# One block for norm, keys, attention and states: transposed tokens, attention with queries on partitions, sums by VectorE scans

### What is the reference?

```python
def rmsnorm(x, w):
    xf = x.astype(jnp.float32)
    y = xf * lax.rsqrt(jnp.mean(xf * xf, axis=-1, keepdims=True) + EPS)
    return (y * w.astype(jnp.float32)).astype(x.dtype)
...
    def block(args):
        q_blk, blk = args
        q_pos = blk * SB_BLOCK + jnp.arange(SB_BLOCK)
        z = jnp.einsum('bqhd,bkhd->bhqk', q_blk, kf) * scale
        before = key_pos[None, :] < q_pos[:, None]
        log_beta = jax.nn.log_sigmoid(z)
        log_rest = jnp.where(before, jax.nn.log_sigmoid(-z), 0.0)
        tail = lax.cumsum(log_rest, axis=3, reverse=True) - log_rest
        a = jnp.exp(jnp.where(before, log_beta + tail, NEG_BIG))
        return jnp.einsum('bhqk,bkhd->bqhd', a, vf)

...
    f_logit = f_raw.astype(f32).reshape(Bsz, S, HG_HEADS, HG_DK)
    f = lb + (1.0 - lb) * jax.nn.sigmoid(f_logit)
    log_f = jnp.log(jnp.maximum(f, HG_F_FLOOR))
    key = (1.0 - lb) * jax.nn.sigmoid(-f_logit)
    q = jax.nn.silu(q_raw.astype(f32)).reshape(Bsz, S, HG_HEADS, HG_DK) * (HG_DK ** -0.5)
...
    def step(state, inp):
        qc, kc, vc, gc = inp
        b = jnp.cumsum(gc, axis=2)
        diff = b[:, :, :, None, :] - b[:, :, None, :, :]
        decay = jnp.exp(jnp.where(causal[:, :, None], diff, NEG_BIG))
        scores = jnp.einsum('bhtk,bhtsk,bhsk->bhts', qc, decay, kc)
        o = jnp.einsum('bhts,bhsv->bhtv', scores, vc) + jnp.einsum('bhtk,bhkv->bhtv', qc * jnp.exp(b), state)
        b_last = b[:, :, -1, :]
        new_state = jnp.exp(b_last)[..., None] * state + jnp.einsum('bhsk,bhsv->bhkv', kc * jnp.exp(b_last[:, :, None, :] - b), vc)
        return new_state, o

...
def hybrid_mixer(h, lb, w_in, hg_norm_w, conv_w, conv_b, dt_bias, a_log, d_skip, ssd_norm_w,
                 w_branch_sb, w_branch_hg, w_branch_ssd, w_out):
    Bsz, S, _ = h.shape
    proj = h @ w_in
    points = [int(p) for p in np.cumsum(IN_SIZES)[:-1]]
    (sb_q, sb_k, sb_v, hg_f, hg_q, hg_i, hg_g, ssd_z, ssd_xbc, ssd_dt,
     gate_sb, gate_hg, gate_ssd) = jnp.split(proj, points, axis=-1)
    heads = lambda t: t.reshape(Bsz, S, SB_HEADS, SB_HEAD_DIM)
    y_sb = stick_breaking_attention(heads(sb_q), heads(sb_k), heads(sb_v))
    y_hg = hgrn2_mixer(hg_q, hg_f, hg_i, hg_g, lb, hg_norm_w)
    y_ssd = ssd_mixer(ssd_z, ssd_xbc, ssd_dt, conv_w, conv_b, dt_bias, a_log, d_skip, ssd_norm_w)
    merged = (jax.nn.sigmoid(gate_sb) * (y_sb @ w_branch_sb)
              + jax.nn.sigmoid(gate_hg) * (y_hg @ w_branch_hg)
              + jax.nn.sigmoid(gate_ssd) * (y_ssd @ w_branch_ssd))
    return merged @ w_out
...
        h = rmsnorm(x, norm1_w[l])
        x = x + hybrid_mixer(h, lower_bounds[l], w_in[l], hg_norm_w[l], ssd_conv_w[l], ssd_conv_b[l],
                             ssd_dt_bias[l], ssd_a_log[l], ssd_d[l], ssd_norm_w[l],
                             w_branch_sb[l], w_branch_hg[l], w_branch_ssd[l], w_out[l])
        h = rmsnorm(x, norm2_w[l])
        x = x + peer_ffn(h, peer_w_q[l], peer_sub_keys[l], peer_u[l], peer_v[l])
    return rmsnorm(x, final_norm_w)


```

### What does the change do?

One function takes the place of the first two stages. The tokens arrive transposed (xT, made on the host) straight in hT; the norm weight and the inverse norm are applied in place. Sums of squares go over the partitions by a matmul with ones. The keys of the first 256 columns are multiplied ahead of the inverse norm, as each chunk of features arrives, and scaled afterwards. Attention has queries on partitions and 512 keys in the free dimension, two heads a unit: a VectorE scan, backwards, gives the tail sums, and the weights are transposed by TensorE ahead of the product with the values. The forget gates are projected with features on partitions, summed by scans, the core's own tokens included, and the decayed keys are transposed for the state product. The first two of the SSD projections move from the third stage to the end of this block, and the third stage no longer makes the own gates. All weights are packed on the host so that each load is contiguous per partition.

```diff
-def norm_and_keys(nc, core, a, prefix, own, hT, kT, v, qT):
...
+def prefix_and_attention(nc, core, a, prefix, own, hT, kT, v, qT, ysbT, bounds, v_own, dt_raw, state, b_own, key_own, raw):
...
+        early = [(c, half) for c in range(2) for half in range(2)]
+        rest = [(c, half) for half in (1, 0) for c in (2, 3)]
+        units = [(hp, half) for half in (1, 0) for hp in range(PAIRS)]
+        pieces = [("v", u, b) for half in (1, 0) for u in range(2) for b in reversed(range(4 * half, 4 * half + 4))]
+        pieces += [("i", u, b) for u in range(2) for b in reversed(range(TB))]
+        V_LATE, V_ALL = 8, 16
+        STEPS, START, LAG = len(pieces) // 2, 2, 2
+        gates = [(c, half) for c in range(HG_HEADS) for half in (1, 0)]
...
         def _(sp):
-            for r, b in enumerate(order):
-
-                if r >= RING:
-                    sp.wait_ge(normed, r - RING + 1)
-                sp.dma_start(xt[:, r % RING, :], xv[:, b, :]).then_inc(x_in[r % RING], 16)
-                if r == 0:
...
+        def _(pe):
+            def first_keys(k):
+                pe.wait_ge(scaled, k + 1)
+                for n, (c, half) in enumerate(early):
+                    last = nc.tensor.matmul(pz[:, n, :], prefix.columns(U_K, k, slice(c * P, (c + 1) * P)), hT[:, k, half * HALF:(half + 1) * HALF],
+                                            start=k == 0, stop=k == KC - 1)
+                last.then_inc(first_step, 1)
+
+            def token_sums():
+                pe.wait_ge(ones_set, 1)
+                pe.wait_ge(added, KC - 1)
+                for half in range(2):
+                    last = nc.tensor.matmul(pa[:, half, :], ones[:, :], square_sum[:, half * HALF:(half + 1) * HALF], start=True, stop=True)
+                last.then_inc(sum_done, 1)
+
+            def keys(n):
+                c, half = rest[n]
+                bank = (pt[:, :], py[:, :], pz[:, 0, :], pz[:, 1, :])[n]
+                if n >= 2:
+                    pe.wait_ge(first_taken, n - 1)
+                for k in range(KC):
...
+                pe.wait_ge(log_done, 1)
+                w = own.view("q")
+                for c in range(4):
+                    for k in range(KC):
+                        last = nc.tensor.matmul(pa[:, 0, c * P:(c + 1) * P], w[:, k, c * P:(c + 1) * P], hT[:, k, OWN], start=k == 0, stop=k == KC - 1)
+                last.then_inc(kq_done, 1)
...
+            def logits(s):
+                hp, half = units[s]
+                if s == 0:
+                    pe.wait_ge(first_taken, len(early))
+                    pe.wait_ge(kq_taken, len(rest) + 1)
+                if s >= 2:
+                    pe.wait_ge(arg_done, s - 1)
+                banks = pz[:, 2 * (s % 2):2 * (s % 2) + 2, :]
+                for j in range(2):
+                    rows = slice(j * SB_DIM, (j + 1) * SB_DIM)
+                    last = nc.tensor.matmul(banks[:, j, :], qT[rows, hp, :], kT[rows, hp, half * HALF:(half + 1) * HALF], start=True, stop=True)
+                if half == 1:
+                    for j in range(2):
+                        last = nc.tensor.matmul(banks[:, j, LAST:HALF], core.const("ident"), core.const("causal_bias"), start=False, stop=True, skip_group_check=True)
+                last.then_inc(z_done, 1)
+
+            def turn(s, j):
+                pe.wait_ge(weights_done, s + 1)
+                if 2 * s + j:
+                    pe.wait_ge(turn_taken, 2 * s + j)
+                for b in range(4):
+                    last = nc.tensor.transpose(pt[:, b * P:(b + 1) * P], sums[:, s % 2, j, b * P:(b + 1) * P], core.const("ident"))
+                last.then_inc(turned, 1)
+
+            def apply(s):
+                hp, half = units[s]
+                pe.wait_ge(turn_taken, 2 * s + 2)
+                pe.wait_ge(piece_taken, V_LATE if half else V_ALL)
+                for b in reversed(range(4)):
+                    for j in range(2):
+                        head = 2 * hp + j
+                        last = nc.tensor.matmul(py[j * SB_DIM:(j + 1) * SB_DIM, hp * P:(hp + 1) * P], v[:, 4 * half + b, head * SB_DIM:(head + 1) * SB_DIM], aT[:, s % 2, j, b, :],
+                                                start=s == 0 and b == 3, stop=half == 0 and b == 0, skip_group_check=True)
+                last.then_inc(y_done, 1)
+
+            def gate_logits(n):
+                c, half = gates[n]
+                unit = U_F + c // 2
+                prefix.wait_loaded(pe, unit)
+                if n < 2:
+                    pe.wait_ge(piece_taken, len(pieces) - 1 + n)
+                else:
+                    pe.wait_ge(plus_exp, n - 1)
+                for k in range(KC):
+                    last = nc.tensor.matmul(pa[:, (n + 1) % 2, :], prefix.columns(unit, k, slice((c % 2) * P, (c % 2 + 1) * P)), hT[:, k, half * HALF:(half + 1) * HALF],
+                                            start=k == 0, stop=k == KC - 1)
+                last.then_inc(f_done, 1)
+
...
+                if n == 0:
+                    pe.wait_ge(y_taken, 1)
+                pe.wait_ge(kd_taken, n + 1)
+                for i, b in enumerate(blocks_of(half)):
+                    last = nc.tensor.matmul(pstate[:, c * HG_DIM:(c + 1) * HG_DIM], kdT[:, n % 2, i * P:(i + 1) * P], vhg[:, b, c * HG_DIM:(c + 1) * HG_DIM],
+                                            start=n == 0 and i == 0, stop=half == 0 and i == 3, skip_group_check=True)
+                last.then_inc(state_done, 1)
+
...
+            prefix.wait_loaded(pe, U_K)
+            for k in range(KC):
+                first_keys(k)
+                if k == KC - 3:
+                    token_sums()
+            prefix.wait_loaded(pe, U_K + 1)
+            for n in range(len(rest)):
+                keys(n)
+            queries()
+            pe.wait_ge(consts_in, 16)
+            for t in range(STEPS):
+                s = t - START - LAG
+                if START <= t < START + SCORED:
+                    logits(t - START)
+                if 0 <= s < SCORED:
+                    turn(s, 0)
+                piece(2 * t)
+                if 0 <= s < SCORED:
+                    turn(s, 1)
+                piece(2 * t + 1)
+                if 0 <= s < SCORED:
+                    apply(s)
+            for n in range(G + KD_LAG):
+                if n >= KD_LAG:
+                    turn_keys(n - KD_LAG)
+                if n < G:
+                    gate_logits(n)
+                elif n < G + 2:
+                    project_x(n - G)
+                if n >= KD_LAG:
+                    states(n - KD_LAG)
...
-            nc.scalar.preload_act_table_set(SQRT)
+            nc.scalar.preload_act_table_set(LOG_EXP)
+            for k in range(KC):
+                act.wait_ge(x_in[k], 16)
+                if k >= 3:
+                    act.wait_ge(added, k - 2)
+                nc.scalar.activation(square_sum if k == 0 else squares[:, k % 2, :], hT[:, k, :], ACT.Square).then_inc(squared, 1)
...
+            def signs(n):
+                bank = pa[:, (n + 1) % 2, :]
+                act.wait_ge(f_done, n + 1)
+                if n >= 2:
+                    act.wait_ge(logf_done, n - 1)
+                if n >= 3:
+                    act.wait_ge(kd_done, n - 2)
+                up, down = e1[:, n % 2, :], e2[:, n % 3, :]
+                nc.scalar.activation(up, bank, ACT.Exp, scale=-1.0)
+                nc.scalar.activation(down, bank, ACT.Exp).then_inc(plus_exp, 1)
+                act.wait_ge(plus_exp, n + 1)
+                nc.scalar.activation(up, up, ACT.Ln, bias=1.0)
+                nc.scalar.activation(down, down, ACT.Ln, bias=1.0).then_inc(plus_ln, 1)
+                act.wait_ge(plus_ln, n + 1)
+                nc.scalar.activation(up, up, ACT.Exp, scale=-1.0)
+                nc.scalar.activation(down, down, ACT.Exp, scale=-1.0).then_inc(sig_done, 1)
...
-            for r in range(TB):
-                dve.wait_ge(std_done, r + 1)
-                nc.vector.reciprocal(stat[:, 2, r:r + 1], stat[:, 1, r:r + 1]).then_inc(rstd_done, 1)
-                dve.wait_ge(rstd_done, r + 1)
-
-                if r >= 2:
-                    dve.wait_ge(turned_done, r - 1)
-                nc.vector.scalar_tensor_tensor(xn[:, r % 2, :], xt[:, r % RING, :], stat[:, 2, r:r + 1], wrow[:, :], ALU.mult, ALU.mult).then_inc(normed, 1)
...
+            def scan(s):
+                hp, half = units[s]
+                dve.wait_ge(softened, s + 1)
+                if s >= 2:
+                    dve.wait_ge(turned, 2 * (s - 1))
+                for j in range(2):
+                    head = 2 * hp + j
+                    initial = 0.0 if half else carry[:, head:head + 1]
+                    nc.vector.tensor_tensor_scan(sums[:, s % 2, j, ::-1], one.broadcast_to([P, HALF]), mag[:, s % 2, j, ::-1], initial, ALU.mult, ALU.add).then_inc(scanned, 1)
+                dve.wait_ge(scanned, 2 * s + 2)
+                if half:
```

(140 more changed lines are left out.)

621 lines of the change are left out of this document (215 added, 406 removed).

### What does the profiler show before the change?

One profiled execution on the slowest core, in us unless ns is written; L12 is line 12 of the kernel. 1 busy time (PEld: TensorE's weight loads), 2 busy tenths in 40 slices (PEclk: granted clock), 3 DMA queues, 4 the chain that ended last, 5 costly groups with the idle time before them and its releaser, 6 DMA issues. The chain is left out here.

```text
span 1062.2 us, 8488 instructions; the slowest of 8 cores (1046.3 to 1062.2 us)
## 1 busy us (share of the span) xinstructions
PE 834.6 (79%) x2950; PEld 500.2 (47%) x2950; DVE 396.5 (37%) x881; ACT 269.1 (25%) x638; POOL 339.6 (32%) x333
## 2 busy tenths in 40 slices
PE   4999989998998899979887815876666648666766
PEld 3456878886776744545433804322222213222222
DVE  3100022224434347531121205754645436545332
ACT  5210013335455524332301101321212112212111
POOL 0000001102333202410000244467667556657650
PEclk9999998999999999989989956898898878889898
DMA  9722210110000230025687599699999999999992
GB/s 267 237 83 77 41 49 1 40 40 1 23 18 1 70 130 1 0 80 172 239 261 238 172 306 287 195 317 329 326 326 318 326 326 322 335 328 319 328 325 115
DMA packets 71945, 195.65 MB, mean 184 GB/s; under 512 B 7392, under 2 KB 18784, under 8 KB 71776
## 3 DMA queue, kind: packets, MB, share of 16 engines
q0 software_dynamic: 36864, 134.23, 39.0%
q1 hardware_dynamic: 35040, 60.89, 18.1%
HBM read 194.58 MB, written 0.52 MB: 184 GB/s over the span
## 5 line engine op out<-in xcount | busy, mean ns | idle before, releaser
L1430 PE MATMUL pe_po<-pe_v_rows,pe_diagonal 128*128 128x512 f32 x512 | 268.2, 679 | 118.4 <-issue 85.4
L1430 PEld LDWEIGHTS pe_po<-pe_v_rows,pe_diagonal 128*128 128x128 f32 x512 | 107.7, 218 | 278.2 <-issue 261.3
L1567 DVE CUSTOM_DVE_ANT_0 hT<-pe_u_rows,hT 128x1024 f32<-128x1024 f32 x128 | 151.8, 1223 | 142.2 <-issue 94.0
L1605 POOL DMA_INDIRECT pe_u_rows<-u_dram,pe_experts x128 | 133.4, 1042 | 179.0 <-DVE pe_experts L1551 119.2
L1605 POOL DMA_INDIRECT pe_v_rows<-v_dram,pe_experts x128 | 130.7, 1021 | 106.5 <-remote 58.0
L408 PE MATMUL at_pf<-prefix_w,hT 128*128 128x256 f32 (+1 forms) x480 | 114.8, 394 | 0.3 <-ACT v_own L487 0.3
L408 PEld LDWEIGHTS at_pf<-prefix_w,hT 128*128 128x128 f32 x480 | 92.7, 196 | 16.3 <-issue 0.7
L607 POOL TENSOR_TENSOR at_soft_parts<-at_mag,at_soft_parts 128x512 fp32r<-128x512 f32 x16 | 20.4, 1276 | 247.1 <-DVE at_soft_parts L591 247.1
L1457 ACT ACTIVATE pe_gelu<-pe_dots 128x2 f32<-128x2 f32 x64 | 13.0, 203 | 263.6 <-issue 143.6
L738 PE MATMUL hg_px<-hT,prefix_w 128*128 128x512 f32 x160 | 70.3, 592 | 0.0
L1401 PE MATMUL pe_pq<-hT,own_w 128*128 128x128 f32 x256 | 35.7, 297 | 30.2 <-issue 25.6
(11 more groups left out here) (281 smaller groups left out, 924.1 us busy)
## 6 DMA issues: line engine op xcount, KB each, us to landing
own_w<-w_in_dram SPq DMA_DIRECT2D x10, 2048.0 KB
prefix_w<-w_in_dram SPq DMA_DIRECT2D x11, 1024.0 KB, 6.8
own_w<-peer_w_q_dram SPq DMA_DIRECT2D x4, 2048.0 KB
own_w<-branch_w_dram SPq DMA_DIRECT2D x3, 2048.0 KB
nk_x<-x_dram SPq DMA_DIRECT2D x8, 512.0 KB, 9.0
own_w<-w_out_dram SPq DMA_DIRECT2D x2, 2048.0 KB
pe_u_rows<-u_dram,pe_experts POOLq DMA_INDIRECT x128
pe_v_rows<-v_dram,pe_experts POOLq DMA_INDIRECT x128, 17.6
```

The costliest lines, as they stand in the source:

```text
L1430: last = nc.tensor.matmul(po[half][:, :], diagonal[:, g % DIAGONALS, x, :], v_rows[:, g % V_RING, x, half * HALF:(half + 1) * HALF], start ...
L1567: nc.vector.tensor_tensor_reduce(products[:, j % 2, :], u_rows[:, g % U_RING, x, :], h2, op0=ALU.mult, op1=ALU.add, scale=1.0, scalar=0.0, ...
L1605: pool.indirect_dma_start(rows[:, x, :], None, table, bass.IndirectOffsetOnAxis(ap=experts[:, j:j + 1], axis=0)).then_inc(arrived, 16)
```

### What were the times without the change?

| | |
|---|---|
| median of 3 runs | 1059.59 us (1055.77 to 1094.35) |
| profiled execution | 1062.2 us on its slowest core (1046.3 to 1062.2 over the cores) |
| busy over the span | TensorE 834.6 us, VectorE 396.5, ScalarE 269.1, GpSimd 339.6 |
| TensorE busy, 100 to 150 us | 48.65 of 50 us |
| TensorE busy, 150 to 200, 200 to 250, 250 to 300, 300 to 350 us | 45.94, 48.57, 43.76, 43.98 us |
| VectorE and ScalarE busy, 300 to 350 us | 23.19 and 26.38 us |
| DMA over the span | 195.65 MB, 18784 packets under 2 KB |

### Did it help?

The edit saved 6.3% of the run time.

The changed kernel takes 992.31 us (median of 4 runs), against 1058.11 us for the kernel before beside it. The ratio is 0.9371 (95% interval 0.9333 to 0.9408), a gain of 66 us where 37.6 were predicted. In some runs of this study some of the cores ran at a lower granted clock and took longer; the ratios leave such runs out.

What follows compares the result with a forecast made beforehand. The prediction took TensorE to bound the kernel up to the third stage. From 1059.6 us it took 14 (start), 25 (attention and gates) and 1 (loads), about 1020 us, stated as 1022 us for missed chains; range 1008 to 1040 us.

Steps and rivals of the forecast that it cites:

- TensorE sets the time up to the third stage: Before the third stage: TensorE sets the time, busy 44 to 49 of every 50 us between 100 and 350 us.
- 13.1 us of waits: In the attention: TensorE's waits on VectorE at the triangular products, 13.1 us, go away with those products.
- The term for attention and gates: Attention and forget gates: about 58 us removed, against added transposes, wider products, bias and waits; 25 us net, counting overlap.
- The triangular products: In the attention: these products go, 23 us busy on TensorE.
- the discount for overlap: Attention and gates: since busy times overlap, only 25 us net was counted for the products removed and added.
- The logits and the products with the values: In the attention: the prediction gave no term for any change in their cost.
- The start: Start of the kernel: transposed tokens let key products begin sooner and four later transposes go; net 14 us earlier.
- the wait for the inverse norm: At the start: an added wait for the inverse norm and its eight multiplies, some 2 to 3 us.
- The scans: In the attention: scans of 512 should hide behind a step of some 13 us, VectorE and ScalarE being half idle.
- The SSD projections that moved: Before the third stage: two projections of 7.03 us each only change places.
- Packed weights: Weight loads: contiguous loads help little, as few waits name them; 1 us.
- the product-key layer stays as it is: Product-key layer, nearly half of the time: unchanged, only starting earlier.

### Why was the prediction wrong, and the gain larger?

The main cause of the gain: the stretch up to the third stage was shortened by about 77 us of its own work and waits (362.8 to 300.0 us in the median core, with 14.1 us moved in), and no single product did that. Its largest measured part is order. Before, the last six to seven attention tiles ran beside the forget gates; both go in turns through VectorE, ScalarE and GpSimd, and those chains, not TensorE, set the pace at 13 to 17 us a tile. Some of that is the gates' own products, but TensorE stood still for 15 us of the 114 us there and ran below full clock. With only the order changed, so that all sixteen tiles run beside plain projections, the kernel before reached its third stage 18.4 us earlier; on core 1, 21.5 us, of which 13.9 us are TensorE standing still less and 7.6 us the same products taking less time.

The parts, for core 1 where the traces are compared (362.8 is 360.7 us there, 300.0 is 298.6):

| part | us | from |
|---|---|---|
| tiles beside plain projections, gates alone | 21.5 | kernel before with only this order, same core |
| start up to the values' first product | 15.8 | 91.44 to 75.65 us in the timelines |
| two heads next to each other on TensorE | 14.2 | kernel after with them moved apart, same core; 1.1 us of it is the causal bias, moved apart too |
| gates' stretch alone | about 10 | 79.8 us with only the order changed, 84.2 - 14.1 us after |
| tail sums by scan | about 6 | 13.6 us of products gone in the new order, 64 transposes of 0.12 us added |
| not separated | about 9 | first tiles, block boundary, the part of the values' products that pairing does not explain, remainder |

Each part was measured or reckoned by itself, and not in the same kernel, so the sum is a reckoning. Why the gates' stretch alone is 10 us shorter was not tested.

Point by point:

- The prediction held that TensorE sets the time up to the third stage, and added gains up as products taken from its queue, with 13.1 us of waits as a term of its own. This is the step that failed. It was wrong for a third of the stretch, where attention tiles and forget gates wait for each other on VectorE and ScalarE: taking the triangular products (25.1 us of TensorE's busy time) out of the kernel before moved the third stage by 1.9 us only, and the waits went to the next product of the tile, 19.7 us where they had been 14.7. The order in which the new block puts attention and gates, worth 18.4 us in the median core, was priced at nothing. The term for attention and gates was 25 us; measured, about 77 us less the start's 15.8, some 61 us.
- The triangular products were put at 23 us busy. They cost 0.93 us a tile, about 15 us. Busy times of products that follow each other closely overlap; the distance between the starts of tiles is the price. This error went the other way, and in part the discount for overlap taken in the sum hid it.
- The logits and the products with the values stood in the sum at nothing, as if they cost the same in the new form. They cost 21 us less by busy time. Pairs of two heads explain 13.4 us in the median core, the causal bias included: with the two heads of a pair moved apart on TensorE the third stage began that much later. Two heads' logits of 64 rows next to each other take 1.13 us, against 1.12 us for one. The Trainium skill, TensorEngine Tiling (Array Packing), section "Key Properties", says that tiles can load weights and multiply in parallel, and its table "Theoretical Speedup" has up to 2 times for a dimension of at most 64. For the logits the trace agrees, with 9.0 us against 18.0; for the values, where only the output is 64 wide, it was 8.8 against 12.7, a factor of 1.4.
- The start was predicted 14 us earlier and came 15.8 us earlier; the first key product began at 10.11 us instead of the estimated 8, but the wait for the inverse norm, put at 2 to 3 us, did not show.
- The scans did hide, as was said: no wait of TensorE on the attention's chain is left in the kernel after, with VectorE busy 39.5 us of 136.4.
- The SSD projections that moved were held to be neutral, and were (0.8 us between the two places at the product-key layer's first product). In the third stage TensorE now waits 11.9 us on VectorE near the end, where it had waited 3.7 us; with the projections put back it waits 3.7 us again.
- Packed weights were put at 1 us, and packing alone brought about that, within noise. It shortened the queries by 4.8 us without the end moving.
- That the product-key layer stays as it is was right as far as the runs can tell: 465.8 us before and 459.3 after in the first profiles, but 456.7 to 469.3 us in six other executions of both kinds of kernel, so the 6.5 us lie within the variation between executions.

### What carries over to other kernels?

When an engine is busy nine tenths of a stretch, look at the distance between the starts of like steps: where like steps come 10 us apart in one part and 13 to 17 in the next, and the engine has waits there, ask whether a chain through other engines sets the second part. If it does, taking work from the busy engine brings little, as the 1.9 us for 25.1 us of products did here. In this kernel it paid to put a long chain beside plain work, and not beside another chain. Products that use half of the rows should stand in pairs on different halves: here two then took the time of one. And the sum of busy times of close products is not what they cost.

### What did the runs show of the hardware?

- Two fp32 products of 64 rows by 512 columns on different halves of the array took 1.13 us together, and one alone 1.12 us. Products of 128 rows with 64 output columns gained less from alternating halves: eight products (sixteen records) took 1.09 us in turns and 1.58 us head after head.
- Four fp32r products of 128x512 in a tile showed 1.57 us of busy time on the mean (25.1 us over 16 tiles), and taking them out shortened the tile by 0.93 us.
- The granted clock was 0.97 and 0.96 before in the stretches in which TensorE was idle for 6 and for 15 us, and 1.00 after in the two that replace them. A projection of 256 columns was 396 ns a record there before and 379 after.
- Loads in contiguous runs (45561 packets instead of 71945, in the kernel before with only the weights packed) moved the end of the kernel by about a microsecond, which is not clear of noise.
